# Hybrid decoder block on eight cores: order of the branch weights' loads and of the last unit's projections

### What does this kernel compute?

```python
u = rmsnorm(h, pre_norm_g)
proj = u @ w_in                       # latents, z_mla, fq, fk, fv, f_logit, z_fox, gate_a, gate_b
# MLA: 16 heads; q, k, v from normed low-rank latents, rotary part, causal softmax attention
y_mla = (o_mla * silu(z_mla)) @ w_br_mla
# FoX: 16 heads of 64; logits get cum[t] - cum[s] of the log forget gates
y_fox = (o_fox * silu(z_fox)) @ w_br_fox
mixed = (sigmoid(gate_a) * y_mla + sigmoid(gate_b) * y_fox) @ w_out
h = h + rmsnorm(mixed, post_norm_g)
```

### What does the change do?

In the last unit (index 15) the first slot's branch weights are asked for at its beginning, and those of slots 1 and 2 behind its own projections. The unit's own projections are dealt over its first 24 groups, and from there on the branches alone over the rest; norms are no longer charged in this unit. The loads' item ("weights", 8) becomes three items ("branch_weights", at).

```diff
--- before.py
+++ after.py
@@ -79,6 +79,7 @@
 COPY_COLS = {"k": 3300, "v": 2000, "q": 3300, "z": 1640, "branch": 1640, "cum": 2048}
 NORM_COLS = 5600
 BRANCH_AFTER = 24
+LOADS = ("weights", "latent_weights", "branch_weights")
 LAG = 3
 EARLY_BRANCH = 8
 UNITS = [(mla, pair) for pair in range(8) for mla in (True, False)]
@@ -168,7 +169,7 @@
         for it in items:
             if it[0] == "cum":
                 out += 512 + COPY_COLS["cum"]
-            elif it[0] not in ("weights", "latent_weights"):
+            elif it[0] not in LOADS:
                 n, cols = matmuls(Proj(*it, None, None))
                 out += n * cols + COPY_COLS[it[0]] * (2 if it[0] == "q" and it[1] else 1)
         return out
@@ -177,7 +178,7 @@
         while items and budget > 0:
             it = items[0]
             if not isinstance(it, Part):
-                if it[0] in ("weights", "latent_weights"):
+                if it[0] in LOADS:
                     plan.append(items.pop(0))
                     continue
                 if it[0] == "cum":
@@ -216,6 +217,8 @@
             for c in range(3):
                 items += of_class(False, pair, c, "qz")
         else:
+            if pair == 7:
+                items.append(("branch_weights", 0))
             items += of_class(False, pair, 3, "kvqz")
             if pair < 7:
                 items.append(("weights", pair + 1))
@@ -224,7 +227,7 @@
                 if pair < 6:
                     items.append(("latent_weights", pair + 2))
             else:
-                items += [("weights", 8)]
+                items += [("branch_weights", 1), ("branch_weights", 2)]
                 held += [("branch", True, k // 4, k % 4, k) for k in range(EARLY_BRANCH)]
         return items, held
 
@@ -232,7 +235,7 @@
     for at, (mla, pair) in enumerate(UNITS):
         plan.append(("unit", (mla, pair)))
         items, held = filler(at)
-        total = columns(items) + NORM_COLS * len(SETS)
+        total = columns(items) + (NORM_COLS * len(SETS) if at < 15 else 0)
         later = columns(held)
         work = 72 * 23 // 24
         placed, done = 0, 0
@@ -246,14 +249,15 @@
                 plan.append(("score", G))
                 if len(late) == LAG:
                     plan.append(("value", late[0]))
-                    placed += NORM_COLS if late.pop(0).last else 0
+                    placed += NORM_COLS if late.pop(0).last and at < 15 else 0
                 late.append(G)
                 done += 1
                 if done == BRANCH_AFTER:
                     items += held
-                budget = -(-total * done // work) - placed
-                if done >= BRANCH_AFTER:
-                    budget += later * (done - BRANCH_AFTER) // (work - BRANCH_AFTER)
+                if at < 15:
+                    budget = -(-total * done // work) - placed
+                else:
+                    budget = total * min(done, BRANCH_AFTER) // BRANCH_AFTER + later * max(done - BRANCH_AFTER, 0) // (work - BRANCH_AFTER) - placed
                 placed += budget - place(items, budget)
         place(items, 1 << 30)
     for G in late:
@@ -1214,11 +1218,10 @@
 
     def pool_attention():
         for what, it in plan:
-            if what == "weights" and it < 8:
+            if what == "weights":
                 pool_weights(it)
-            elif what == "weights":
-                for at in range(3):
-                    pool_branch_weights(at)
+            elif what == "branch_weights":
+                pool_branch_weights(it)
             elif what == "cum" and it[0] == CUM_STEPS - 1:
                 qg.wait_ge(dve_done, "sums")
                 if pool_last:
```

### What does the profiler show before the change?

How to read it: one execution, slowest core, us unless ns; L and a number is a source line. 1 busy time by engine, 2 the same in 40 slices (tenths; PEclk the granted TensorE clock), 3 DMA queues, 4 the chain that set the end, 5 groups by cost and what they waited for, 6 DMA issues and landing times.

```text
span 2026.6 us, 34438 instructions; the slowest of 8 cores (2020.1 to 2026.6 us)
## 1 busy us (share of the span) xinstructions
PE 1867.0 (92%) x11239; PEld 949.9 (47%) x11239; DVE 921.4 (45%) x1523; ACT 1338.7 (66%) x1569; POOL 463.5 (23%) x735
## 2 busy tenths in 40 slices
PE   2666999999999999999999999999999998899998
PEld 1443544454445444544544454445445544444443
DVE  4575435543643364447344643554365332221127
ACT  3684677777777787778777777777777785511123
POOL 4574112111221122111111211211121111112432
PEclk9797999999999999999999999999999998999999
DMA  5542001100110010010001000110010022055318
GB/s 153 147 131 38 24 4 30 17 7 6 27 18 6 6 27 17 6 27 9 15 9 24 13 14 6 27 20 7 6 27 8 6 89 37 3 138 105 51 25 288
DMA packets 47085, 82.07 MB, mean 40 GB/s; under 512 B 10816, under 2 KB 24640, under 8 KB 46720
## 3 DMA queue, kind: packets, MB, share of 16 engines
q1 hardware_dynamic: 32016, 56.43, 8.9%
q0 software_dynamic: 14896, 23.43, 7.4%
HBM read 85.17 MB, written 18.11 MB: 51 GB/s over the span
## 4 chain that ended last, share of the span: by engine, by line
PE 77%; DVE 9%; issue 5%; ACT 4%; DMA 3%; POOL 2%; SPq 0%; DVEq 0%; ACTq 0%; POOLq 0%
PE ST L624 20%; PE OP L641 19%; PE PJ L578 6%; PE PJ L573 5%; PE PJ L553 5%; DVE REGM L832 3%; PE PJ L582 3%; PE OP L686 2%; PE ST L688 2%; PE PJ L688 2%; PE ST L686 2%; PE PJ L494 2%; ACT PTR L799 2%; DVE SM L969 1%; DVE SM L973 1%
## 5 line engine op out<-in xcount | busy, mean ns | idle before, releaser
L799 ACT ACTIVATE PTR<-ST 128x1024 bf16<-128x1024 f32 x1152 | 1149.4, 1024 | 401.3 <-PE ST L624 382.9
L832 DVE CAST REGF<-PJ 64x512 bf16<-64x512 f32 (+2 forms) x280 | 183.3, 655 | 459.1 <-PE PJ L573 187.7
L641 PE MATMUL OP<-PTR,REGF 128*128 128x512 bf16 (+3 forms) x1344 | 343.9, 348 | 11.2 <-POOL PTR L1212 8.7
L624 PE MATMUL ST<-REGM 128*128 128x512 bf16 (+3 forms) x1344 | 346.0, 351 | 8.4 <-ACT PTR L799 7.4
L624 PE MATMUL ST<-REGF 68*128 68x512 bf16 (+3 forms) x1344 | 344.4, 348 | 4.2 <-ACT PTR L799 0.9
L641 PE MATMUL OP<-PTR,REGM 128*128 128x512 bf16 (+3 forms) x1344 | 344.8, 350 | 2.3 <-DVE SM L977 2.3
L1212 POOL TENSOR_SCALAR_AFFINE_SELECT PTR<-PTR 128x128 bf16<-128x128 bf16 (+1 forms) x256 | 104.1, 407 | 756.8 <-ACT PTR L799 751.5
L641 PEld LDWEIGHTS OP<-PTR,REGF 128*128 128x128 bf16 x1344 | 123.9, 97 | 140.1 <-issue 19.1
L641 PEld LDWEIGHTS OP<-PTR,REGM 128*128 128x128 bf16 x1344 | 125.2, 98 | 130.1 <-issue 11.4
L624 PEld LDWEIGHTS ST<-REGF 68*128 68x128 bf16 x1344 | 117.5, 97 | 131.6 <-issue 42.3
L624 PEld LDWEIGHTS ST<-REGM 128*128 128x128 bf16 x1344 | 115.4, 98 | 126.5 <-issue 48.0
(11 more groups left out here) (168 smaller groups left out, 1628.5 us busy)
## 6 DMA issues: line engine op xcount, KB each, us to landing
REGF<-xl SPq DMA_DIRECT2D x33, 512.0 KB, 4.2
WT<-w_grp POOLq DMA_DIRECT2D x56, 256.0 KB, 5.3
og_rows<-SM SPq DMA_DIRECT2D x64, 128.0 KB, 1.7
REGM<-xl SPq DMA_DIRECT2D x16, 512.0 KB, 6.1
out<-REGF SPq DMA_DIRECT2D x22, 256.0 KB, 4.0
REGM<-og_rows SPq DMA_DIRECT2D x8, 512.0 KB, 8.4
REGF<-og_rows SPq DMA_DIRECT2D x8, 512.0 KB, 15.1
out<-SM SPq DMA_DIRECT2D x10, 256.0 KB, 3.1
```

Source lines behind the costliest of these rows:

```text
L624: t = te.matmul(ST[s][:, bank, at:at + n], lhsT=key_block(G, blk)[0:rows, :], rhs=query_tile(G)[0:rows, G.M * 512 + off:(G.M + 1) * 512], ...
L641: t = te.matmul(OP[G.slot_o][:, off:512], lhsT=value_block(G, blk), rhs=PT[G.n % 4][:, c0:c0 + n], start=(G.first and j == 0), stop=(G.las ...
L799: ae.activation(out=PT[it.n % 4], in_=ST[it.n % 2][:, :, :].rearrange("p a b -> p (a b)"), func=AF.Exp, scale=float(MLA_SCALE if it.mla el ...
L832: ve.tensor_copy(out=out, in_=in_).then_inc(*dve_done.up(*event))
```

### What were the times without the change?

| | |
|---|---|
| median of 3 runs | 2026.08 us (2025.7 to 2231.64) |
| the profiled execution | 2027.68 us; span of its slowest core 2026.6 us |
| TensorE busy | 1867.0 us, 92% of the span |
| ScalarE busy | 1338.7 us, 66% |
| VectorE busy | 921.4 us, 45% |
| POOL busy | 463.5 us, 23% |

### Did it help?

The kernel needs nearly the same time, 0.49% less.

| | before | changed |
|---|---|---|
| median of 12 runs each | 2027.7 us | 2016.73 us |
| ratio of the times, 95% interval | | 0.9951 (0.994 to 0.9963) |
| profiled execution | 2027.68 us | 2013.08 us |
| last unit, mean of eight cores (least to most) | 124.2 us (122.9 to 125.4) | 112.9 us (111.8 to 113.7) |

A forecast was written before the change was run, and what follows sets the result against it. TensorE was taken to bound the kernel, its last unit taking 124.8 us over a 101.5 floor. Terms -8.2 - 2.0 + 1.1 - 1.7 + 0.2 - 1.0 = -11.6 gave 2016.1 us profiled, 2014.5 median; range 2010 to 2021.

The forecast's parts named there:

- (a): Last unit, before the first branch: TensorE's 8.16 us wait for weights goes, -8.2 us.
- (b): Last unit, behind the wait for weights: ten matmuls at half the clock, 2.0 us, go, -2.0.
- cover of the read-back rows: Gated MLA rows read back land by 1669, the first branch wants them near 1676.3: 7 us of cover.
- (c): Last unit, TensorE's waits between one branch and the next: 7.4 us against 6.2 before, +1.1.
- (d): Last unit, half clock behind the longest wait between branches, now 2.3 us: 1.7 us paid again, net 0.
- rival two: The clock holds through the 2.3 us wait: 2012.8 us, or 2011.5 if the norm isn't in the way; chance 0.20.
- (e): Last unit, groups without projections last as long as their exponential: five lose 0.8 us instead of 2.5, -1.7.
- (f): Last unit's tail and leftover idle: a fourth empty tail group +0.2 us, the leftover 1.5 falls to 0.5, -1.0.
- Rival four: Short waits between branches swing the clock, three waits of 1.09 at 1.7 us each: 2019.6 us; chance 0.10.
- Rivals three: The wait only moves: first branch finds banks or read-back rows late, or leftovers don't shrink: 2020.2 us; chance 0.12.
- five: POOL reaches the first weight request late, so only the gain from fewer empty groups remains: 2024 us; chance 0.06.
- six: Slower: VectorE's norms stand before more branches' products, 3.0 us per meeting, up to 2032.5 us; chance 0.04.

The follow-up runs named there:

- e3: Changed kernel with only VectorE's order in the last unit altered, a due norm going behind the branch's product; unit 110.2 us, ratio to before 0.9927.
- e5: Changed kernel with BRANCH_AFTER 12 in place of 24, so own projections over 12 groups and first branch in group 12; unit 119.3 us, ratio to before 0.997.

### Why was the prediction right?

The time came out at 2016.73 us for 2014.5, inside the range, and the gain is 9.9 us with 7.5 to 12.2 for 11.6. By its steps:

- (a) and (b), the wait for the weights and the half clock behind it, -10.2: the early requests alone took 10.6 off the unit, 0.2 of them because the clock behind 1.95 us fell on four cores there and on five before. Right.
- The requests on POOL cost nothing: right; the next gate product of the unit began only at 1649.80, and behind the four later ones POOL stood idle until the mask at 1679.00.
- The cover of the read-back rows was given as 7 us. In the changed kernel on core 3 the reads start at 1653.30, the DMA share falls in the stretch from 1668 to 1670, and the first branch came at 1674.65, so about 6 were left. With a branch at 22 us instead of 32 the wait was 3.4 to 9.2. Right that nothing waited, and the margin is thinner than it looked: with weight requests amid the read-back it took up to 19.7 us.

```profile
1653.30 4.56 SPq L1366 DMA_DIRECT2D REGM<-og_rows  x8
```

```profile
1668.00:1670.00 2.00, 2.00 (x14) 1.12 (x13) 1.56 (x3) 1.94 (x3) 0.00 (x0) 1.00 0.17 68
```

- (c) waits between branches, 7.4 in all: 7.5 measured. The single ones were 0.97, 1.09, 0.85, 1.09, 0, 2.3, 1.09 and came as 0.87, 1.08, 0.81, 1.19, none, 2.48, 1.08. That the norm stands in the way of one product was the least certain step, as the trace before had no such meeting. It came where the placement put it, and e3 took it away.
- (d) half clock behind the longest wait, 1.7 again: right on five cores of eight, the slowest among them; rival two described the other three. What decides on which cores it falls stays open: behind waits of 1.95 to 2.5 us four, five and all eight did.
- (e) and (f), -2.5 for the groups without filler and the leftovers: the whole unit fits (113.4 for 113.2 us on the slowest core), but the split doesn't. Dealing is worth 0.9 us net at the same clock, with its extra waits of 1.3 counted in, so its gross gain is about 2.2 rather than 2.5. The early requests gave 0.2 more than forecast, the clock aside, and the two misses nearly cancel: that the sum fits so closely is in part luck.
- Rival four, that short waits swing the clock, didn't come. With the six waits of 0.81 to 1.19 us left alone in e3, all cores take the unit in 110.14 to 110.37 us. The waits of 1.25 and 1.5 us in e5 lowered the clock on no core either. Only 1.95 us and more did. The Trainium skill (TensorE: Matmul & The Clock Gate, A second HAM failure mode: psum-queue depth-cycling) tells of a kernel whose frequent micro-idles between matmul groups made the clock swing. In the traces of this kernel no wait of up to 1.5 us did.
- Rivals three, five and six didn't come; e5 is the place where three would have begun. One sum of the prediction is off: from 2014.5 us, slower by 40 us would take 17 collisions at 3.0 each, and not 14; nothing hangs on it.

### What carries over to other kernels?

Look where a request stands in its engine's queue, not only how long the transfer takes: here the queue put it beside its first use, and moving it where its condition was long met gave 10 of 11 us. Before spreading filler ever earlier, find the next input that the earlier work needs and what else loads it. When two banks serve one tile, order the halves so that the first bank's reader runs under the second half: that was worth 9.5 us here, where the change itself gave 11.3.

### What did the runs show of the hardware?

A stall of TensorE of 1.95 to 2.5 us between dense matmuls lowered the granted clock to 1.2 GHz (0.50 in the windows) on some cores and left it whole on others, in the same program: on five of eight before and in the changed kernel, on four with the early requests alone, and on all eight with the dealing alone. It cost 1.5 to 1.7 us each time, and once 3.1. Waits of 0.8 to 1.5 us, up to six in one unit, never did.

The read-back of eight tiles of 512 KB took 14.2 to 19.7 us in e5, where four weight requests went out some 10 us after its start, and about 12 to 15 in the changed kernel, where none did. On core 0 in e5 the mean share of the DMA engines stayed at 1 to the end while the rate fell from 326 to 184 and 156 GB/s.
